# One hybrid layer on one core: small TensorE work of the front regrouped, projection tiles moved behind the first expert chunks, row returns spread over the last expert pass, final sums before the last transpose

## The edit

- In the front: the identity is made first on GpSimd, and the vectors are transposed after x. The sample rows of `v` are transposed whole. Returns of `vg` rows stand behind the state steps. The samples' part of the mix is made for all tiles in one step (`mixS`), and the samples' `o` rows are transposed in two blocks (`oTS`). The router's logits are made with the router's weights stationary in four column groups, in two steps, and the four groups are then added by three matmuls against `of_group`, which also turn them (`logits`).
- In the gap: the projection's weights lie in two places, so that its slot can be loaded again after five tiles; the other three tiles and the transposed routing weights go behind the first pass's gate chunks (`beside_first_pass`). The first two passes stand outside the loop.
- In the last pass: the rows of the pair before go back in four steps between the chunks, into other banks (`last_pass`).
- At the end: `third(f)` follows its own gate tile, the final sums of squares stand before the last transpose, and ScalarE's square root is called once more on a spare element ahead of them.

The diff, cut:

```diff
@@ -76,6 +76,7 @@
     XS_BANK, VEC_BANK = 1, 2
+    VECTORS = 4 * KT + H + DV // P
@@ -95,13 +96,14 @@
     for f in range(KT):
-        plan += z("vg", f) + [("vT", KT - 1) if f == 0 else ("vgT", f - 1)] + between[f]
+        rows_back = [("vT", KT - 1) if f == 0 else ("vgT", f - 1)]
+        plan += z("vg", f) + (between[f] + rows_back if between[f] and between[f][0][0] == "dS" else rows_back + between[f])
...
             [("kv", c + 1, h) for h in range(H)] + [("so", c)] + z("gb", c) + [("so", c + 1)] + z("gb", c + 1) + \
-            [("mix", c), ("mix", c + 1)]
+            ([("mixS",)] if c == 0 else []) + [("mix", c), ("mix", c + 1)]
     for c in range(0, KT, 2):
-        plan += z("r", c, c + 1) + z("ga", c, c + 1) + [("oT", c), ("oT", c + 1)]
+        plan += z("r", c, c + 1) + z("ga", c, c + 1) + ([("oTS",)] if c == 0 else []) + [("oT", c), ("oT", c + 1)]
@@ -166,7 +168,8 @@
         PROJ_SLOT = 4
-        proj = view(ring, PROJ_SLOT * FRONT_SLOT, PK, D)
+        IN_GAP = 5
+        proj = view(ring, PROJ_SLOT * FRONT_SLOT, PK, IN_GAP * P)
@@ -209,7 +212,8 @@
         kmask = front_buffer(2, DK)
-        is_sample = front_buffer(NS)
+        of_group = sb("of_group", [P, P // H])
+        is_sample = of_group[:, 0:NS]
@@ -241,6 +248,7 @@
         SWT = [view(regE, KT * T + i * T, T) for i in range(2)]
+        logitsT = SWT[1]
@@ -393,7 +402,8 @@
-        ROUTER_BANK, ROW_BANKS, PW_BANKS = 3, ((4, 5), (6, 7), (0, 1)), (2, 4, 5, 6, 7, 2, 4, 7)
+        LOGITS_BANK = 6
+        ROUTER_BANK, ROW_BANKS, PW_BANKS = 3, ((4, 5), (6, 7), (0, 1)), (2, 4, 5, 6, 7, 2, 4, 5)
@@ -401,6 +411,7 @@
         SCATTER_WIDE = ((4, 5), (6, 7), (4, 5), (6, 7))
+        SCATTER_LAST, LAST_NEEDS = ((4, 5), (6, 4), (5, 6), (5, 6)), (0, 1, 3, 6)
@@ -482,10 +493,11 @@
             sp.wait_ge(z_done, 2 * (NFRONT - 3))
-            sp.dma_start(proj, w_ple_proj[0].rearrange("(k p) f -> p k f", p=P)).then_inc(ld_proj, 16)
+            for to, cols in ((proj, slice(0, IN_GAP * P)), (proj_rest, slice(IN_GAP * P, D))):
+                sp.dma_start(to, w_ple_proj[0, :, cols].rearrange("(k p) f -> p k f", p=P)).then_inc(ld_proj, 16)
...
             load(0)
-            sp.wait_ge(pw_done, KT)
+            sp.wait_ge(pw_done, IN_GAP)
@@ -537,16 +549,15 @@
             link = chained(pool, pool_step)
+            link(pool.memset(ident[:, :], 0.0))
+            pool.affine_select(out=ident[:, :], in_=ident[:, :], compare_op=ALU.not_equal, fill=1.0, base=0,
+                               pattern=[[-1, P]], channel_multiplier=1).then_inc(ident_ready, 1)
+            pool.memset(ones[:, :], 1.0)
...
             pool.memset(wgk2, 0.0)
-            pool.memset(ident[:, :], 0.0)
...
             pool.memset(upto[:, :], 1.0)
-            pool.memset(ones[:, :], 1.0)
-            pool.memset(scanmask, 1.0)
-            link(pool.memset(vrows, 0.0))
-            pool.affine_select(out=ident[:, :], in_=ident[:, :], compare_op=ALU.not_equal, fill=1.0, base=0,
-                               pattern=[[-1, P]], channel_multiplier=1).then_inc(ident_ready, 1)
+            link(pool.memset(scanmask, 1.0))
@@ -666,12 +677,7 @@
                     for b, rows, t0 in BLOCKS:
-                        if (kind, b) == ("vT", NB):
-                            r0 = f // 2 * GROUP
-                            ins = mm(out[r0:r0 + rows, b * P:(b + 1) * P], src[:, t0:t0 + rows], ident[:, :],
-                                     start=True, stop=True)
-                        else:
-                            ins = turn(out[0:rows, b * P:(b + 1) * P], src[:, t0:t0 + rows], ident[:, :])
+                        ins = turn(out[0:rows, b * P:(b + 1) * P], src[:, t0:t0 + rows], ident[:, :])
@@ -702,22 +708,26 @@
                                          skip_group_check=True)
+                elif kind == "mixS":
+                    pe.wait_ge(vn_ready, 1)
+                    pe.wait_ge(dw_ready, 1)
+                    for k in range(KT):
+                        h = k * MH // KT
+                        ins = mm(out[:, k * NS:(k + 1) * NS], vn[0:NS, NB, k * P:(k + 1) * P], dw[:, h * NS:(h + 1) * NS],
+                                 start=True, stop=True)
...
                         pe.wait_ge(vn_ready, NB + 1)
-                        pe.wait_ge(dw_ready, 1)
...
                     for b in range(NB):
-                        mm(out[:, b * P:(b + 1) * P], vn[:, b, f * P:(f + 1) * P], WT[:, h, :], start=True, stop=True)
-                    ins = mm(out[:, L:T], vn[0:NS, NB, f * P:(f + 1) * P], dw[:, h * NS:(h + 1) * NS],
-                             start=True, stop=True)
+                        ins = mm(out[:, b * P:(b + 1) * P], vn[:, b, f * P:(f + 1) * P], WT[:, h, :], start=True, stop=True)
+                elif kind == "oTS":
+                    pe.wait_ge(o_ready, 2)
+                    for i in range(DV // P):
+                        ins = turn(out[:, i * P:(i + 1) * P], o_s[:, i * P:(i + 1) * P], ident[:, :])
                 elif kind == "oT":
-                    pe.wait_ge(o_ready, 2)
                     for b, rows, t0 in BLOCKS[:NB]:
-                        turn(out[:, t0:t0 + rows], o_tok[0:rows, b, f * P:(f + 1) * P], ident[0:rows, 0:rows])
-                    h, half = divmod(f, DV // P)
-                    r = slice(GROUP * h, GROUP * h + NS)
-                    ins = turn(out[:, L:T], o_s[r, half * P:(half + 1) * P], ident[r, r])
+                        ins = turn(out[:, t0:t0 + rows], o_tok[0:rows, b, f * P:(f + 1) * P], ident[0:rows, 0:rows])
@@ -735,9 +745,8 @@
                             ins.then_inc(misc_done, 1)
-                    if b == 0:
-                        pe.wait_ge(ld_vec, 16 * 6)
-                        turn(bank[VEC_BANK][:, 0:40], vrows[0:40, :], ident[0:40, 0:40]).then_inc(early_turned, 1)
+                pe.wait_ge(ld_vec, 16 * 6)
+                turn(bank[VEC_BANK][:, 0:VECTORS], vrows[0:VECTORS, :], ident[0:VECTORS, 0:VECTORS]).then_inc(early_turned, 1)
@@ -774,22 +783,31 @@
-            def router_step(k):
-                pe.wait_ge(hg_ready, k + 1)
+            def router_step(ks):
+                for k in ks:
+                    pe.wait_ge(hg_ready, k + 1)
+                    j = k % HALF * E
+                    ins = mm(bank[LOGITS_BANK][j:j + E, 0:T], wrtv[:, k, :], hgT[:, k, :], start=(k < HALF), stop=(k >= HALF),
+                             skip_group_check=True)
+                return ins
+            def logits():
+                pe.wait_ge(logits_out, 1)
                 for b, rows, t0 in BLOCKS:
-                    ins = mm(bank[ROUTER_BANK][0:rows, b * E:(b + 1) * E], hgT[:, k, t0:t0 + rows], wrtv[:, k, :],
-                             start=(k == 0 and b == 0), stop=(k == KT - 1), skip_group_check=True)
-                if k == KT - 1:
-                    ins.then_inc(router_done, 1)
+                    ins = mm(bank[ROUTER_BANK][0:rows, b * E:(b + 1) * E], logitsT[:, t0:t0 + rows], of_group[:, :],
+                             start=(b == 0), stop=True, skip_group_check=True)
+                ins.then_inc(router_done, 1)
...
                     z_tile(*x[1:])
-                    if x[1] == "wo" and x[2] == 0:
+                    if x[1] == "wo" and x[2] == HALF:
                         pe.wait_ge(ld_router, 32)
-                    elif x[1] == "wo":
-                        router_step(x[2] - 1)
+                        for n in range(len(misc) - MBANKS, len(misc)):
+                            pe.wait_ge(*freed(mby, misc_free, n))
+                        router_step(range(HALF))
@@ -812,7 +830,8 @@
                 for k in range(PK):
-                    ins = mm(bank[PW_BANKS[f]][:, 0:T], proj[:, k, f * P:(f + 1) * P], pTv[:, k, :],
+                    w, at = (proj, f * P) if f < IN_GAP else (proj_rest, (f - IN_GAP) * P)
+                    ins = mm(bank[PW_BANKS[f]][:, 0:T], w[:, k, at:at + P], pTv[:, k, :],
@@ -825,18 +844,17 @@
-            router_step(KT - 1)
-            for n in range(len(misc) - MBANKS, len(misc)):
-                pe.wait_ge(*freed(mby, misc_free, n))
+            router_step(range(HALF, KT)).then_inc(logits_done, 1)
             rows_of_block(0)
+            logits()
...
                 ins = mm(bank[ROUTER_BANK][0:rows, SUMS + b:SUMS + b + 1], hsq_sum[:, t0:t0 + rows], ones[:, 0:1],
-                         start=True, stop=True)
+                         start=False, stop=True, skip_group_check=True)
...
                 rows_of_block(b)
-            pe.wait_ge(ld_proj, 16)
+            pe.wait_ge(ld_proj, 32)
@@ -959,7 +977,11 @@
                 weights_step(main, GATE_ROWS, tokens, chunks(0, 2))
+                if q == 0:
+                    beside_first_pass()
                 weights_step(main, UP_ROWS, tokens, chunks(2, 3))
+                if q == 0:
+                    pe.wait_ge(pw_ready, KT)
@@ -984,6 +1006,37 @@
+            def last_pass(chunks):
+                j, (pair, half), added = E - 1, pair_of(E - 1), returns(E - 1)
```

(157 more changed lines are left out.)

## What the kernel has to compute

```python
def hybrid_layer(x, p, s0, ...):
    hn = rms_norm(x, norm1_g)
    q, k, v, r, gk, u, vg, ga, gb = jnp.split(hn @ w_in, idx, axis=-1)
    log_a = jax.nn.log_sigmoid((gk @ w_gk2 + b_gk).astype(jnp.float32)) / GATE_NORMALIZER
    o, s_new = gla_chunked(q, k, v, log_a, s0)              # chunks of 64 tokens, 4 heads
    o_a = rms_norm(o, gla_norm_g).reshape(N, L, GLA_DV_T).astype(x.dtype) * jax.nn.silu(r)
    u = jax.nn.gelu(u, approximate=False)
    vn = layer_norm(jax.nn.gelu(vg, approximate=False), v_norm_g, v_norm_b)
    mix = causal_chunk_mix(vn.reshape(N, L, MIX_HEADS, MIX_DH), w_sp, b_sp).reshape(N, L, D_GMLP)
    o_b = u * mix
    h = x + (jax.nn.sigmoid(ga) * o_a + jax.nn.sigmoid(gb) * o_b) @ w_o
    h = h + moe(rms_norm(h, norm2_g).reshape(N * L, D_MODEL), w_router, b_router,
                w_gate, b_gate, w_up, b_up, w_down, b_down).reshape(N, L, D_MODEL)
    h = h + jax.nn.sigmoid(rms_norm(h, norm3_g) @ w_ple_gate) * (p @ w_ple_proj)
    return h, s_new, vn                                     # y = rms_norm(h, final_g)
```

## Where the time went without the edit

| | |
|---|---|
| time, median of 3 runs | 1295.65 us (1295.31 to 1296.09) |
| profiled execution: time, span of the core | 1295.68 us, 1293.9 us |
| granted TensorE clock, mean | 0.996 |
| TensorE busy, matmuls | 1240.9 us (96%) |
| VectorE, ScalarE, GpSimd busy | 355.4, 231.9, 23.8 us |
| moved by DMA | 455.86 MB, mean 352 GB/s |
| moved by DMA in slices 12 to 38 of 40 | 416 to 430 GB/s |

### One profiled run, no edit

How to read it: one execution, slowest core, us unless ns; L and a number is a source line. 1 busy time by engine, 2 the same in 40 slices (tenths; PEclk the granted TensorE clock), 3 DMA queues, 4 the chain that set the end, 5 groups by cost and what they waited for, 6 DMA issues and landing times.

```text
span 1293.9 us, 15866 instructions
## 1 busy us (share of the span) xinstructions
PE 1240.9 (96%) x6250; PEld 682.0 (53%) x6250; DVE 355.4 (27%) x942; ACT 231.9 (18%) x435; POOL 23.8 (2%) x52
## 2 busy tenths in 40 slices
PE   8999999999999999999989999999999999999897
PEld 6876777888534354343434454444343543434356
DVE  3423622224512222122222212232122221212136
ACT  2322323113211211111111111111111111111123
POOL 1000120000000000000000000000000000000000
PEclk9999999999999999999999999999999999999998
DMA  9632576951899999999999999999999999999960
GB/s 294 207 122 74 164 231 200 366 194 71 325 416 427 428 428 428 427 429 430 428 427 428 428 426 420 428 428 429 426 427 429 428 428 428 429 429 427 426 276 34
DMA packets 70789, 455.86 MB, mean 352 GB/s; under 512 B 6606, under 2 KB 40700, under 8 KB 46164
## 3 DMA queue, kind: packets, MB, share of 16 engines
q1 hardware_dynamic: 65056, 443.82, 83.5%
q0 software_dynamic: 2608, 9.08, 2.1%
q10 hardware_dynamic: 3076, 2.27, 0.6%
HBM read 449.33 MB, written 5.83 MB: 352 GB/s over the span
## 4 chain that ended last, share of the span: by engine, by line
PE 75%; DMA 20%; DVE 3%; ACT 1%; issue 1%; POOL 0%; ACTq 0%; DVEq 0%; SPq 0%; POOLq 0%
PE bank L861 37%; PE bank L627 17%; DMA ring<-in_w_up_dram 16%; PE bank L877 5%; PE bank L896 4%; PE bank L921 3%; DMA ring<-in_w_gate_dram 2%; PE bank L1074 2%; PE bank L869 2%; DMA out_dram<-ring 1%; DVE regC L1496 1%; DVE regC L1514 1%; PE bank L884 0%; PE bank L697 0%; PE bank L702 0%
## 5 line engine op out<-in xcount | busy, mean ns | idle before, releaser
L861 PE MATMUL bank<-ring,regC 128*64 128x512 f32 x2080 | 459.5, 595 | 24.8 <-DVE regC L1514 11.2
L861 PEld LDWEIGHTS bank<-ring,regC 128*64 128x64 f32 x2080 | 145.4, 137 | 302.1 <-issue 269.6
L1496 DVE TENSOR_TENSOR regC<-bank,biasT 128x512 f32<-128x512 f32 x62 | 42.9, 692 | 617.7 <-PE bank L869 616.2
L861 PE MATMUL bank<-ring,xe_odd 128*64 128x512 f32 x896 | 198.7, 594 | 7.4 <-DMA ring<-in_w_up_dram 6.3
L627 PE MATMUL bank<-regA,ring 128*128 128x264 f32 x832 | 195.1, 391 | 0.0
L627 PEld LDWEIGHTS bank<-regA,ring 128*128 128x128 f32 x832 | 155.9, 191 | 33.2 <-issue 4.4
L861 PEld LDWEIGHTS bank<-ring,xe_odd 128*64 128x64 f32 x896 | 62.8, 137 | 131.5 <-issue 116.8
L877 PEld LDWEIGHTS bank<-regC,regB 128*128 128x128 f32 x816 | 96.0, 192 | 13.8 <-issue 12.8
L877 PE MATMUL bank<-regC,regB 128*128 128x128 f32 x816 | 100.6, 277 | 0.3 <-ACT regE L1887 0.3
L1933 ACT ACTIVATE regD<-bank 128x512 f32<-128x512 f32 x62 | 37.0, 597 | 240.9 <-PE bank L861 240.9
L1521 DVE TENSOR_TENSOR hT<-hT,bank 128x264 f32<-128x264 f32 x144 | 56.5, 425 | 60.6 <-PE bank L896 30.5
(11 more groups left out here) (337 smaller groups left out, 677.7 us busy)
## 6 DMA issues: line engine op xcount, KB each, us to landing
ring<-in_w_up_dram SPq DMA_DIRECT2D x64, 2048.0 KB, 26.5
ring<-in_w_down_dram SPq DMA_DIRECT2D x64, 2048.0 KB, 28.3
ring<-in_w_gate_dram SPq DMA_DIRECT2D x64, 2048.0 KB, 23.4
ring<-in_w_in_dram SPq DMA_DIRECT2D x28, 1024.0 KB, 5.6
out_dram<-ring POOLq DMA_DIRECT2D x9, 512.0 KB, 5.3
ring<-in_state_gla_dram POOLq DMA_DIRECT2D x8, 512.0 KB, 5.7
ring<-in_w_o_dram SPq DMA_DIRECT2D x4, 1024.0 KB, 6.8
ring<-in_w_ple_gate_dram SPq DMA_DIRECT2D x2, 2048.0 KB, 35.4
```

The source lines that it names most:

```text
L861: ins = mm(bank[b][n * CAP:(n + 1) * CAP, :], lhs(k + i), by_k[s][:, i, n * 512:(n + 1) * 512], start=(k + i == 0), stop=(k + i == KT - 1))
L1496: return v.tensor_tensor(out, v_in, bias.to_broadcast([P, HALF, 2, CAP]), ALU.add)
```

## Measured

New time over old: 0.9883, so faster.

| | before | after |
|---|---|---|
| time, median | 1295.48 us (4 runs, 1294.03 to 1296.09) | 1280.63 us (4 runs, 1280.34 to 1280.89) |
| profiled execution: time, span | 1295.68, 1293.9 us | 1280.34, 1278.6 us |
| TensorE busy | 1240.9 us | 1232.8 us |

The ratio is 0.9883, 95% interval 0.987 to 0.9895: 14.85 us less, at the granted clock of before (0.995 to 0.996).

The account below looks back on a forecast made before the run. TensorE's queue was to bound the front, the experts' weight stream (about 428 GB/s) the middle, a chain of waits the end. Front 8.3, gap 0, last pass 2.7 and tail 2.0 us sum to 13.0: 1282.7 us, range 1277 to 1289.

Parts of the forecast that it names:

- The front: Stretch before the experts, where TensorE hardly waits: work leaving its queue there should come off, 8.3 us in all.
- a shorter front moves the whole stream: Experts' weights, about 428 GB/s: full depth only once the first pass returns its slots, so an earlier front moves everything.
- The sample rows of `v`, of the mix and of `o`: In the front: whole transposes for these rows were to save about 2.2 us together.
- The router: End of the front: eight matmuls in column groups plus one addition, about 3 us less, less 0.9 for ScalarE's trip.
- The two waits for the masked scores: In the front: TensorE's waits of 2.5 and 2.0 us ahead of masked scores, counted as 2.0 us saved.
- The start: Beginning of the front: waits for the identity and the vectors, 2.0 us saved together, since x must still land.
- The gap: Between front and first pass: three projection tiles (2.7 us) move but still precede chunk 2, so 0 beyond the front.
- The stall of some 17 us: First pass: top-4, selection and moved tiles stall it, the stream starts late, 1300 us; slower overall had chance 0.02.
- The last pass: End of the experts: down matmuls held by row returns; with those earlier only the activation chain remains, 2.7 us saved.
- The tail: From the last gate matmul to the statistics: one addition and the transposes leave the chain, 2.0 us saved.

## Afterwards

### Why the sum was right and its terms were not

The change took 14.85 us off, 1295.48 to 1280.63 us; 13.0 us and 1282.7 us had been forecast, inside the range of 1277 to 1289. That the sum came so near was luck: the front was 5.6 us larger than its term, and the end of the experts, put at 2.7 us shorter, became 1.6 us longer.

**The main cause is the front.** With the six savings of the front alone the kernel took 1281.43 us against 1295.66 of before, 14.2 us less, as much as the whole change within the spread of the runs (1280.49 to 1282.56 and 1280.34 to 1280.89 us). In the traces the first gather starts 13.89 us earlier after the change (318.64 to 304.75 us).

**That a shorter front moves the whole stream was right.** The forecast held that the experts' weights stream without a break from the first pass, so that an earlier first pass moves the end by as much. From the first pass's third chunk to the last up chunk the chain takes 897.22 us before and 895.94 after; 14.0 us at the one end became 15.3 at the other. Nearly all of these 1.3 us are there with the front alone too (896.04), and what makes them is not settled; the forecast had nothing for them. The DMA engines are at 90% or more in both pages from the twelfth slice to the thirty-eighth.

**The front's size was the step that failed.** 8.3 us had been put on it; the traces show 14.6 up to the router's end, less 0.7 up to the first gather.

- The sample rows of `v`, of the mix and of `o` had been priced at 2.2 us together. They gave 2.81, 2.53 and 2.40, 7.7 us, and alone they took 8.3 us off the time (1287.32 against 1295.66). The forecast gave no working for its price. The trace shows for `v` what was missed: a float32 matmul for eight tokens takes 0.32 us, as much as three transposes (0.33 us), and the transposes ahead of it and the tile behind it lose another 0.1 us each: 4.29 against 3.89 us for each tile.
- The router had been put at 3.0 us less 0.9 for the trip through ScalarE. It gave 3.87 us, and the trip cost 0.72 us up to the first gather: 3.15 instead of 2.1.
- The two waits for the masked scores, put at 2.0 us, gave 2.23.
- The start had been put at 2.0 us and gave 0.73 in this trace. The transposes of x began 0.04 us earlier, since x itself lands no sooner, and the first tile, which began 1.8 us earlier, took 5.89 us instead of 4.79. In the execution with the front alone it took 3.83 us. In the slow case the trace has 3 or 4 matmuls in each microsecond up to 14 us, in the fast one 5 or 6, with the granted clock recorded as 1.00 in both; what slows it is not settled.

**The gap gave nothing, as forecast, and cost a little.** The three projection tiles behind the first gate chunks still stand ahead of the third chunk. With the gap put back the changed kernel took 1279.92 us, 0.7 us less, and the third chunk started 17.04 us after the first gather instead of 17.61. The stall of some 17 us that was feared as the strongest way to a slower kernel did not come: this stretch was 17.73 us before.

**The last pass was the other step that failed.** 2.7 us had been put on it, since its down matmuls waited for the row returns. They do start 2.3 us earlier behind the last up chunk (7.15 us after its start instead of 9.44), near the forecast. But TensorE now waits 2.04 us for the activations with nothing to do, and behind that wait the granted clock is 0.50, the lower of its two levels, for some 3.5 us: the down matmuls take 8.81 instead of 7.10 us. With the wait filled by four unused matmuls the clock stayed at 1.00 and they took 7.04 us, in one execution. So 1.7 of the 2.3 us were given back, a loss that the forecast had left out; from the last up chunk to the last row returns the new last pass is 0.6 us shorter than the old one behind the same front (18.89 against 19.47 us).

**A loss that no step had.** Against the kernel before, the way from the last up chunk to the last returns became longer, 17.26 to 18.89 us, because TensorE then waits 2.26 us for nothing that a semaphore or a transfer explains. The same wait, 2.9 us with the 0.7 of ScalarE's copy in it, is there with the front alone, with the old gap, with the old last pass and with the filled wait; it is not there with the sample rows alone. With one gather removed from a branch that TensorE skips, 96 instructions that never run, the returns came 0.71 us after the last down matmul instead of 2.93. But they then stopped once for 0.45 us, and 1.2 us of the 2.2 came back. The kernel took 1276.73 us; its profiled execution shows that 1.7 us of the rest come from a faster first tile. So the cause is where the code behind the jump lies; that the other edits of the front moved it there is argued, from which kernels have the wait and which do not. That the wait is the code's arrival is what the runs suggest and do not show: the profile's instruction queue moves a packet at the start of the wait, but one stands at the same place with the shorter jump, and no row ties either to TensorE. The Trainium skill, in "Runtime: NRT & Kernel Launch", section "Instruction fetch mechanics", says that a taken branch whose target lies outside the pages that are loaded forces a fetch before execution goes on; the wait of 2.2 us that went with the shorter jump agrees with that.

**The tail was nearly right.** Put at 2.0 us for the final sums ahead of the last transpose, it gave 1.72: from the last gate matmul to the statistics 5.28 us before and 3.56 after. A table load of ScalarE of 1.28 us, which before ran beside the chain (at 1285.51 us), now stands in it:

```profile
1268.40 0.45 DVE regC L1800
...
1269.31 1.28 ACT L2133
...
1271.94 0.29 DVE small L1806 x3
```

### What to carry to other kernels

Price a small step on TensorE by the spacing of the large ones around it, with and without the step, and not by its columns: here the matmul for eight tokens took 0.32 us, as long as the two transposes for 256 (0.31). Before wait time is taken out from ahead of a stretch of matmuls, ask what TensorE does instead: here an idle of 2.0 us was followed by a lower clock that cost 1.7 us. When a kernel has a jump over code that rarely runs, look at the first instruction behind it after every change of length, even of code far away.

### What was not expected of the hardware

- The lower clock also appears in the front. Between 44 and 50 us, where TensorE makes some four microseconds of transposes between two rows of output tiles, the mean granted clock was 0.81 before and 0.84 after; it is 0.50 for some 3.5 us, from within the transposes or from their end on. In the profiled execution with the sample rows alone it was 1.00 there, and the way from the first `k` tile to the second `v` tile's row return took 40.00 us instead of 41.74: the dip does not come every time, and its absence is worth 1.7 us. The window in the three kernels, before, after and with the sample rows alone (window, us, busy us and instructions of TensorE, its weight loads, VectorE, ScalarE and GpSimd, then granted clock, DMA share, GB/s):

```profile
44.00:50.00 6.00, 6.00 (x34) 4.87 (x33) 2.21 (x7) 1.17 (x3) 0.00 (x0) 0.81 0.88 274
44.00:50.00 6.00, 6.00 (x34) 4.81 (x33) 2.71 (x10) 1.17 (x3) 0.00 (x0) 0.84 0.79 249
44.00:50.00 6.00, 6.00 (x39) 4.95 (x38) 2.72 (x10) 1.17 (x3) 0.00 (x0) 1.00 0.84 259
```

- An idle of TensorE is not always followed by the lower clock. The wait of 2.9 us ahead of the last row returns left the clock at 1.00 with the front alone, after the change, with the old gap and with the filled wait (returns in 2.05 us); with the old last pass it fell to 0.50 behind it, and the returns took 2.85 us.
- Executions of one kernel differ by 0.5 to 5.4 us: 1280.34 to 1280.89 us for the changed kernel, 1278.05 to 1283.45 for the one with the filled wait. Differences under a microsecond between medians were read here from the chains alone.
